# Modulation products moved from the layer openings on TensorE into the branch merges on VectorE

### Which function is being tuned?

```python
for l in range(DEPTH):
    mod_lat = (silu(c) @ w_ada[l] + b_ada[l])[:, None, :]     # [1024] @ [1024, 3072]
    mod_ctx = silu(c_ctx) @ w_ada[l] + b_ada[l]
    u_c, gate_c = adaln_modulate(h_ctx, mod_ctx)              # shift and scale -> u, gate kept
    u_x, gate_x = adaln_modulate(h_lat, mod_lat)
    pc, px = split_proj(u_c @ w_in[l]), split_proj(u_x @ w_in[l])
    ...                                                       # four branches: ya, yb, yc, yd
    out_x = merge_branches((ya_x, yb_x, yc_x, yd_x), px['merge'], w_br[l], w_out[l])
    h_lat = post_norm(h_lat, gate_x * out_x, ln_g[l], ln_b[l])
    ...                                                       # h_ctx likewise, in the first layer only
```

### What does the change do?

Only groups 0 to 3 of the first layer stay in its opening. The first layer's gate groups are computed in its own first merge; the second layer's groups 0 to 3 in the first layer's second and third merges; the second layer's gate groups, for the latent tokens alone, in its own second and third merges. The weights come in half pieces of 256 KB into a ring of three buffers of their own (`ad_w`), through the same queue. VectorE multiplies each half piece, 128 rows of 512 columns, by the conditioning value of each row and adds it up in `ad_sum`, once per conditioning vector; TensorE then sums over the 128 partitions, for groups 0 to 3 straight into columns. The bias is added on one partition ahead of that sum, or to the gate rows behind it. Some semaphores are folded into others, the second layer's opening loads its first three projection weights ahead of its tables, and ScalarE splits no weights in the first blocks of the first layer's opening.

```diff
@@ opening: the steps "ada" 4 and 5 of layer 0, and "ada" and "turn" of layer 1, leave
+def conditioned(l, n):
+    if l == DEPTH - 1:
+        return ((l, 3 + n),) if 0 < n < 3 else ()
+    if n == 0:
+        return ((l, 4), (l, 5))
+    if l + 1 < DEPTH and n < 3:
+        return ((l + 1, 2 * n - 2), (l + 1, 2 * n - 1))
+    return ()
...
+        def conditions(a):
+            return (0,) if a[0] == DEPTH - 1 and a[1] >= 4 else (0, 1)
+        def products_before(l, n, p):
+            if len(conditioned(l, n)) < 2:
+                return 0
+            return (3, 3, 2, 0)[p]
...
@@ SyncE
+            def condition_loads(parts, n):
+                for _ in range(min(n, len(parts))):
+                    (l, a), k = parts.pop(0)
+                    x = taken[0]
+                    if x >= AD_RING:
+                        sp.wait_ge(sems["ad_used"], x - AD_RING + 1)
+                    sp.dma_start(ad_w[:, x % AD_RING, :], A["w_ada"][l, a, k // 2][:, k % 2 * 512:k % 2 * 512 + 512])\
+                        .then_inc(ad_ld[x % AD_RING], 16)
+                    taken[0] += 1
             def gate_loads(l, n):
                 stored_by(stored[0])
...
+                parts = [(g, k) for g in conditioned(l, n) for k in range(KT)]
+                condition_loads(parts, AD_RING)
                 for d in range(KT):
                     if d < WOVEN:
                         sp.dma_start(sg[:, d, 0:w], logits[l, n, d, :, 0:w]).then_inc(sg_ld[d // 4], 16)
                     pieces(1 if d >= x else 0)
+                    condition_loads(parts, 2)
...
                 pieces(1)
+                condition_loads(parts, len(parts))
...
+                if l:
+                    pieces(3)
                 open_loads(l)
-                pieces(3)
+                if l == 0:
+                    pieces(3)
...
@@ TensorE
+            def condition_sum(group):
+                l, a = group
+                bank = 2 * (nslot[0] % 2)
+                ln.take("ad_used", KT)
+                claim(bank)
+                if a < 4:
+                    for j in range(4):
+                        for r in range(2):
+                            last = pe.matmul(ps[:, bank, 2 * j + r:2 * j + r + 1], ad_sum[:, r, j * P:(j + 1) * P],
+                                             ones[:, 0:1], start=True, stop=True)
+                else:
+                    rs = conditions(group)
+                    for r in rs:
+                        last = pe.matmul(ps[0:2, bank, :], row_of_ones[r], ad_sum[:, r, :], start=r == 0,
+                                         stop=r == rs[-1])
+                ln.done(last, "ad_sum")
+                lend("ada_mod" if a < 4 else "ada_row", bank)
             def merge(l, n):
...
                 project(full, "mg_sg")
+                if waiting:
+                    condition_sum(waiting.pop(0))
                 ln.take("mg_y", BT)
                 for p in range(4):
+                    if p == 3 and waiting:
+                        condition_sum(waiting.pop(0))
                     hi, lo = piece()
...
@@ VectorE
+            def condition_product(group, k, place):
+                x = used[0]
+                used[0] += 1
+                dve.wait_ge(ad_ld[x % AD_RING], 16 * (x // AD_RING + 1))
+                for r in conditions(group):
+                    part, c = ad_sum[:, r, :], cs[:, k, r:r + 1]
+                    if k == 0:
+                        ins = ts(part, ad_w[:, x % AD_RING, :], c, None, ALU.mult)
+                    else:
+                        ins = stt(part, ad_w[:, x % AD_RING, :], c, part, ALU.mult, ALU.add)
...
+                ln.step(ins, "ad_used")
...
                     ln.step(tt(b_lo[:, j, 0:w], yv[:, 0:w], b_hi[:, j, 0:w].bitcast(f32), ALU.subtract), "mg_y")
+                    products(2)
...
                 for p in range(4):
+                    if p in (0, 3):
+                        summed_up()
+                    products(products_before(l, n, p))
                     ln.take("mg_sg", 2)
```

More of the change, by code:

```diff
@@ L120, in opening @@
         yield "tap", 3, 0
-        yield "ada", 4, 0
-        yield "ada", 4, 1
         yield "stat", 4, 0
@@ L126, in opening @@
         yield "tap", 3, 1
-        yield "ada", 4, 2
-        yield "ada", 4, 3
         yield "put", 2, 0
@@ L133, in opening @@
         yield "tap", 3, 2
-        yield "ada", 5, 0
-        yield "ada", 5, 1
         yield "put", 2, 1
@@ L138, in opening @@
         yield "tap", 3, 3
-        yield "ada", 5, 2
-        yield "ada", 5, 3
         yield "unit", 5, 0
@@ L155, in opening @@
         return
[L156 to L159, removed]
+    yield "sum", 3, 0
+    yield "sum", 4, 0
     yield "nrm", 3, 0
[L161 to L167, removed]
+    yield "sum", 5, 0
+    yield "nrm", 4, 0
+    yield "gain", 3, 0
     yield "nrm", 5, 0
@@ L170, in opening @@
     yield "stat", 0, 0
-    yield "turn", 1, 0
     for t in range(4):
         yield "tap", 0, t
-        yield "ada", 2, t
         if t == 0:
@@ L178, in opening @@
             yield "stat", t, 0
-    yield "turn", 2, 0
     yield "blk", 0, 0
@@ L182, in opening @@
     yield "tap", 1, 0
-    yield "ada", 3, 0
     yield "blk", 0, 1
@@ L186, in opening @@
     yield "tap", 1, 1
-    yield "ada", 3, 1
     yield "put", 0, 0
@@ L190, in opening @@
     yield "tap", 1, 2
-    yield "ada", 3, 2
     yield "put", 0, 1
     yield "tap", 1, 3
[L194 to L200, removed]
-    yield "blk", 1, 0
-    for q in range(4):
-        yield "ada", 5, q
-        yield "u", q, 0
[L205 to L213, removed]
+    for i in range(NT):
+        yield "unit", i, 0
+    yield "blk", 1, 0
+    yield "u", 0, 0
+    yield "blk", 1, 1
+    yield "u", 1, 0
+    yield "put", 1, 0
+    yield "blk", 1, 2
+    yield "u", 2, 0
+    yield "put", 1, 1
+    for q in range(3, 8):
+        yield "u", q, 0
+def conditioned(l, n):
[6 more added lines that the diff above has]
+    return ()
 def projecting(l):
@@ L302 @@
 HELD = 5
+AD_RING, BIAS_AT = 3, 32
 OUT_AT = CONV_OF[STREAM.index((DEPTH - 1, "out", 0, 0))]
@@ L361, in trunk @@
         names = ("stream_used", "w_hi", "w_ready", "fence_pe", "fence_act", "fence_dve", "act_step", "dve_step",
-                 "ada_silu", "ada_row", "ada_t", "ada_mod",
+                 "ada_silu", "ada_row", "ada_t", "ada_mod", "ad_used", "ad_sum",
                  "f_mlp", "f_arg", "f_sin", "f_h4", "f_sd", "f_w4", "f_fo", "f_oc", "f_ev", "f_stage",
@@ L365, in trunk @@
                  "cv_tap", "cv_done", "cv_silu", "q_sq", "q_sum", "q_sum_ok", "kv_t", "kv_tok",
-                 "k_sum", "k_sd", "k_norm", "k_t", "k_t_ok", "k_t_dve", "ab_w", "ab_ps", "ab_f", "ab_t", "ab_z", "ab_act", "ab_g",
-                 "cum_ps", "cum_exp",
+                 "k_sum", "k_sd", "k_norm", "k_t", "k_t_ok", "k_t_dve", "ab_dve", "ab_pe", "ab_act",
+                 "cum_exp",
                  "g_gm", "g_d", "g_ed", "g_kk", "g_qk", "g_m", "g_a", "g_c", "g_x0",
@@ L379, in trunk @@
         sems = {n: es.enter_context(nc.semaphore(n)) for n in names}
+        ad_ld = [es.enter_context(nc.semaphore(f"ad_ld{i}")) for i in range(AD_RING)]
         bada_ld = [es.enter_context(nc.semaphore(f"bada_ld{i}")) for i in range(2)]
@@ L434, in trunk @@
         mod = sb("mod", [P, 16, 2])
-        grow = sb("grow", [2, D])
+        grows = sb("grow", [BIAS_AT + 1, D])
+        grow = grows[0:2, :]
         sel = sb("sel", [2, 2, P])
@@ L447, in trunk @@
         near = slice(0, 64), slice(64, P)
+        row_of_ones = cst[:, C_EPS, 2:4], cst[:, C_EPS, 3:5]
+        mod_bias = grows[BIAS_AT:BIAS_AT + 1, :]
         fz = net[0:33, 0:TOK]
@@ L543, in trunk @@
             sil_s = sb("sil_s", [P, max(SCAN_SILU), TOK], stack=m)
+            ad_sum = sb("ad_sum", [P, 2, 512], stack=m)
+            ad_w = sb("ad_w", [P, AD_RING, 512], stack=m)
         with ExitStack() as m:
@@ L807, in outputs @@
                     sp.dma_start(dst[P * i:P * i + P, :], acc_t[:, i, :]).then_inc(sems["st_h"], 16)
-            stored = [0]
+            stored, taken = [0], [0]
             def gate_stores(l, n, j):
@@ L841, in gate_loads @@
                     pieces(1 if d >= x else 0)
+                    condition_loads(parts, 2)
+                    if d == 0 and n == l:
+                        load(grow, A["b_ada"][l][:, 4 * 512:6 * 512], "ld_const")
+                    if d == 0 and 0 < n < 3 and l + 1 < DEPTH:
+                        load(mod_bias, A["b_ada"][l + 1][0:1, 1024 * (n - 1):1024 * n], "ld_const")
                 pieces(1)
+                condition_loads(parts, len(parts))
             def layer_inputs(l):
@@ L856, in open_loads @@
                 for kind, a, b in opening(l):
-                    if kind == "ada" and (a, b) in ((0, 3), (1, 0), (2, 0), (3, 0), (4, 0), (5, 0)):
+                    if kind == "ada" and (a, b) in ((0, 3), (1, 0), (2, 0), (3, 0)):
                         if a >= 2:
```

(97 more changed lines are left out.)

### What does the profiler show before the change?

The page is one execution under the profiler, slowest core; times in us unless marked ns, Lnnn a source line. Parts: engine busy times, 40 slices in busy tenths (PEclk is TensorE's granted clock), DMA queues, the critical chain, the costliest instruction groups (busy, mean ns, idle before and its releaser), DMA issues.

```text
span 2761.2 us, 50245 instructions
## 1 busy us (share of the span) xinstructions
PE 2632.7 (95%) x21342; PEld 2268.3 (82%) x21342; DVE 1542.8 (56%) x2752; ACT 947.1 (34%) x1498; POOL 560.8 (20%) x232
## 2 busy tenths in 40 slices
PE   7899999999999999999999989899999999999998
PEld 1399888899999999997897538888778788888776
DVE  5755777427654443434647764668738643352656
ACT  0335333322322343224532233443343334433541
POOL 0122000120113211321023502200131132242032
PEclk9999999999999999999999999999999999999999
DMA  7421000332222112220134552100153331332033
GB/s 251 160 75 48 16 30 24 110 117 97 81 89 90 61 54 102 79 91 33 34 120 150 192 197 78 47 26 26 42 181 109 113 106 53 109 115 69 24 122 115
DMA packets 95165, 250.97 MB, mean 91 GB/s; under 512 B 11010, under 2 KB 32516, under 8 KB 94432
## 3 DMA queue, kind: packets, MB, share of 16 engines
q1 hardware_dynamic: 84170, 219.56, 23.9%
q10 hardware_dynamic: 10774, 28.19, 2.9%
HBM read 205.12 MB, written 35.26 MB: 87 GB/s over the span
## 4 chain that ended last, share of the span: by engine, by line
PE 84%; DVE 8%; ACT 3%; issue 2%; DMA 2%; SPq 0%; ACTq 0%; DVEq 0%
PE ps L1012 19%; PE ps L1014 19%; PE ps L1013 19%; PE ps L1020 6%; PE ps L1029 3%; PE ps L1041 2%; PE ps L1638 2%; PE ps L1152 2%; PE ps L1669 2%; PE ps L1652 2%; PE ps L1666 2%; PE ps L1198 1%; DVE t_gcv L2366 1%; PE ps L1106 1%; DMA t_raw<-in_w_ada 1%
## 5 line engine op out<-in xcount | busy, mean ns | idle before, releaser
L973 POOL TENSOR_TENSOR t_wlo<-t_raw,t_whi 128x1024 fp32r<-128x1024 f32 x217 | 534.1, 2462 | 2125.9 <-ACT t_whi L1775 2125.8
L1012 PE MATMUL ps<-t_u_hi,t_whi 128*128 128x384 f32 (+1 forms) x2368 | 845.5, 357 | 17.6 <-ACT t_oT L1846 6.7
L1014 PE MATMUL ps<-t_u_hi,t_wlo 128*128 128x384 f32 (+1 forms) x2368 | 825.9, 349 | 0.0
L1013 PE MATMUL ps<-t_u_lo,t_whi 128*128 128x384 f32 (+1 forms) x2368 | 825.1, 348 | 0.0
L1775 ACT ACTIVATE t_whi<-t_raw 128x1024 fp32r<-128x1024 f32 x235 | 248.3, 1057 | 773.9 <-PE ps L1014 704.7
L1012 PEld LDWEIGHTS ps<-t_u_hi,t_whi 128*128 128x128 f32 x2368 | 445.8, 188 | 52.7 <-issue 19.5
L1014 PEld LDWEIGHTS ps<-t_u_hi,t_wlo 128*128 128x128 f32 x2368 | 445.3, 188 | 23.7
L1013 PEld LDWEIGHTS ps<-t_u_lo,t_whi 128*128 128x128 f32 x2368 | 446.3, 188 | 21.0 <-issue 0.5
L1846 ACT ACTIVATE t_grp<-ps 128x256 f32<-128x256 f32 (+2 forms) x192 | 80.6, 435 | 232.5 <-PE ps L1029 134.5
L1012 PE MATMUL ps<-t_b_hi,t_whi 128*128 128x384 f32 (+1 forms) x384 | 137.7, 358 | 6.3 <-DVE t_acc L2358 3.4
L2366 DVE SCALAR_TENSOR_TENSOR t_gcv<-ps,t_par,t_gcv 128x128 f32<-128x128 f32 (+8 forms) x192 | 84.8, 494 | 98.0 <-ACT t_gcv L1846 96.2
(11 more groups left out here) (322 smaller groups left out, 3926.7 us busy)
## 6 DMA issues: line engine op xcount, KB each, us to landing
t_raw<-in_w_in SPq DMA_DIRECT2D x184, 512.0 KB, 3.6
t_raw<-in_w_ada SPq DMA_DIRECT2D x48, 512.0 KB, 4.5
t_raw<-in_w_br SPq DMA_DIRECT2D x32, 512.0 KB, 3.8
t_raw<-in_w_out SPq DMA_DIRECT2D x24, 512.0 KB, 3.8
t_sg<-gate_logits SPq DMA_DIRECT2D x28, 384.0 KB, 4.3
hs<-t_hstage ACTq DMA_DIRECT2D x20, 512.0 KB, 4.5
t_hring<-hs SPq DMA_DIRECT2D x20, 512.0 KB, 6.1
t_prob<-t_pT ACTq DMA_DIRECT2D x56, 128.0 KB, 2.1
```

The costliest lines, as they stand in the source:

```text
L973: pool.tensor_tensor(lo, raw[:, s % RAW, :], hi.bitcast(f32), ALU.subtract)\
L1012: pe.matmul(o, lh, rh, start=first, stop=False)
L1013: pe.matmul(o, lh, rl, start=False, stop=False)
L1014: return pe.matmul(o, ll, rh, start=False, stop=last)
```

### How fast was the old version?

| what | value |
|---|---|
| time, median of 3 runs (lowest to highest) | 2761.86 us (2759.05 to 2762.22) |
| span of the profiled execution | 2761.2 us |
| TensorE busy | 2632.7 us (95%) |
| VectorE busy | 1542.8 us (56%) |
| ScalarE busy | 947.1 us (34%) |
| GpSimd busy | 560.8 us (20%) |
| line 1152 on TensorE, 192 instructions | 93.5 us |
| transfers of `w_ada`, 48 of 512 KB | 4.5 us from issue to landing |

### Faster or slower?

The kernel now needs 5.3% more time.

The change makes the kernel slower: 2905.66 us (2900.92 to 2913.23, 4 runs) against 2760.45 us for the kernel before on the same chip, a ratio of 1.0531 with a 95% interval from 1.0514 to 1.0547. The profiled execution spans 2899.1 us, 137.9 us more than before.

The account below looks back on a forecast made before the run. The prediction took TensorE to bound the kernel, except in the openings. Its terms, -27 and -12 us in the openings and +18 us in the merges, sum to -21 us: 2741 us, 8 times in 10 between 2727 and 2757.

Parts of the forecast that it names:

- 27 and 12 us saved in the two openings: Second layer's opening: all 24 pieces leave, VectorE then sets the pace, 27 us saved; first layer's: eight pieces leave, 12 us.
- 18 us lost in the merges: In the merges, which TensorE fills completely: 12 us for its own sums and 6 us of waits for late products.
- 12 by TensorE's sums: In the merges, TensorE's own sums lie on its path: 1.5 to 2 us for each of eight groups, 12 us.
- 6 by waits for late products: In the merges, TensorE waits for VectorE's late products: 6 us.
- it fits, barely: In the merges, VectorE's products fit its idle time: 2.6 us between gate tiles, 3.8 us against two idles of 2.18.
- The reason named for a slower kernel: All five merges: products stretched to 2.48 us by GpSimd delay TensorE and next weights, 10 us each; near 2775 us; slower 0.08.
- an operation stretches beside GpSimd: In the merges, VectorE's 128x768 product with the gates took 2.48 us, not 0.96, taken as held up by GpSimd's weight splits.

### Why was the prediction wrong?

It said 2741 us, in a range from 2727 to 2757: 27 and 12 us saved in the two openings, and 18 us lost in the merges, 12 by TensorE's sums and 6 by waits for late products. The kernel took 2905.66 us, and the merges lost 157.7 us.

**The main cause** is a wait in the load queue that the change put ahead of the projection weights. SyncE issues all loads in order, and a half piece of modulation weights has to wait until VectorE has used up an older one. Behind it stands the next projection weight; ScalarE splits that weight ahead of evaluating the gate; VectorE multiplies with that gate before it comes to the products that free the half piece. This closed circle takes 14.7 us per gate tile where TensorE needs 8.3. With the half pieces loaded two steps later in the queue, and nothing else altered, the kernel took 2789.8 us: 116 us of the 145 us were this. With ScalarE's gate put ahead of its split, and the queue left as the change has it, it took 2794.8 us. With the products narrowed to one column, so that their work on VectorE was nearly gone and its signals stayed, it still took 2884.0 us.

The Trainium skill (DMA: Bandwidth & Descriptors, section "Anatomy of one DMA — SWDGE (gpsimd) path") says that DMA engines don't wait on semaphores: a wait is made by the issuing sequencer ahead of the dispatch. The trace agrees: SyncE stood 48.0 us at that one line in the first layer's first merge, with the projection weights behind it.

**The step that failed** is the one that set the merges' waits at 6 us, because VectorE's products fit into its idle time ("it fits, barely"). They nearly do: with the half pieces loaded later, TensorE waited 1.1 us in all in the first layer's first merge, and 11.5 us for the sums' input in the five merges together. But the fit was worked out for VectorE alone, and what waited for VectorE's signal wasn't followed: SyncE, 48.0 us in one merge. The reason named for a slower kernel had the one load queue and the next weights in it, but as the effect of products stretched by GpSimd, at 10 us a merge and 2775 us in all (with the sums' 12 us its own terms come to 2785). Measured were 26 to 39 us a merge, and the stretching isn't the trigger, as narrowing the products to one column made the kernel only 22 us faster.

**What else was off:**
- TensorE's sums were put at 12 us, the low end of 1.5 to 2 us for each of eight groups. In the kernel with the half pieces loaded later they are busy 14.5 us, and TensorE waits 11.5 us for their input; the five merges together stay 38.5 us above before, not 18. A part of it is the clock: after such a wait of 3.8 us the merge's instructions followed each other at 0.32 us, where they take 0.17 us at the full clock.
- That an operation stretches beside GpSimd was right: four products took 5.00 us beside a low part and 2.86 us without.
- The second layer's opening was to save 27 us and saved 11.2. The prediction counted on VectorE setting the pace with TensorE's time gone. It didn't count on the lower granted clock: 0.78 from 1653 to 1739 us, with spectrum blocks of up to 6.0 us where they had taken 3.7. With 45 us of unused products put back there (and the half pieces loaded later), at a clock of 1.00, the opening was as long as without them (163.8 and 164.2 us). How much of the missing 16 us is the clock's, and how much VectorE's pace, stays open.
- The stretch from the start to the first merge, with the first layer's opening in it, was to save 12 us and saved 13.2. That term held, though the clock fell to 0.90 there too (85 to 120 us).

With the loop cut by the later loads, then, the change still costs: 15.0 and 10.4 us saved in the openings stand against 38.5 us lost in the merges, by the stage times of that trace. The profiled execution was the fastest of four (2780.57 us), so these stages place 13 us of the 32 us by which the median stays above the kernel before; the rest is open.

### What carries over to other kernels?

Before moving work into a full stage, follow its signal as well as its time: ask which queue waits for it, what stands behind that wait in the same queue, and whether that leads back to the work itself. A load that has to wait for a buffer belongs behind the loads that the critical engine needs next, or into a step where its wait has long been met. And work taken off TensorE in a stage that another engine paces may be worth less than its time: here 45 us of it, put back, made the stage no longer, and without it TensorE waited and ran at a lower clock.

### What did the runs show of the hardware that was not expected?

The granted clock of TensorE falls in stretches where it waits, and the work behind the wait is slower. From 554 to 562 us of the changed kernel, with TensorE idle, it was 0.57, and 0.58 in the next 8 us, when TensorE was already at work again; that is near the lower of its two levels (1.2 of 2.4 GHz). In the second layer's opening it was 0.78 with TensorE busy 48.3 of 86 us, and blocks of eight instructions took up to 6.03 us; it was 1.00 with TensorE busy 81.5 of 87 us through products that served nothing, and such a block took 3.67 us. The Trainium skill (TensorE: Matmul & The Clock Gate, section "Part 1: The HAM clock gate") says that the throttled state is the default and activity releases it; these rows agree.
